# A decoder layer whose first projections run on unscaled x, with the norm's inverse root applied at evacuation

## The edit

- x comes by channel chunks instead of by thirds of the tokens, between the first two weight blocks. Each chunk is multiplied by the norm's weight and rounded (ScalarE), its low part is taken (VectorE), and ba and ka0 accumulate chunk by chunk, before the root is known.
- The squares of the chunks are added by VectorE into two buffers; six matmuls (`sx`) instead of 48 make the sums. The inverse root `rb` multiplies the projections when VectorE evacuates them (`eka`, `eva`, `ekb`), or, per token, the transposed gates and values (`rtok`). These evacuations were ScalarE's before.
- Steps get other times: gate steps (`gt`, `gc`), the small ones (`small`, `lam`) and the bias rows come later; the inverse is cut into five parts, with the evacuations of kb2 and kb3 between them; its final transposes become a step `turn`. The window of x for later stages (`xw`, `hw`) is made by GpSimd.

The core of the diff (left out: buffer placement, semaphore declarations, waits that follow from them, one `gp` buffer instead of two, the transposes of `rb` in step `gt`, the two removed definitions `lower` and `square_x`):

```diff
 
-INV_ROWS = ((1, 12), (12, 20), (20, 26), (26, BLK))
+INV_ROWS = ((1, 12), (12, 20), (20, 26), (26, 28), (28, BLK))
 
...
-        on(s, act=n + 1)
         if s[:2] in ("ka", "va"):
+            on("e" + s, dve=n + 1, act=n + 1.02)
             on(s, dve=n + 1.05)
             on("s" + s, act=n + 1.5)
+        elif s[:2] == "kb":
+            on("e" + s, dve=n + 1, act=n + 1.02)
+        else:
+            on(s, act=n + 1)
...
         if s[:2] == "kb":
-            on("n" + s, pe=n + 1 + 2 * third, act=n + 1.75, pool=n + (2.3 if h in "01" else 3.3))
+            on("n" + s, pe=n + 1.85, act=n + 1.9, pool=n + (2.3 if h in "01" else 3.3))
...
+            on("t" + s, pe=n + 1 + third, act=n + 1.5, dve=n + 1.4)
     for h in range(H):
-        on(f"rows{h}", pe=2 + third * (1 + h // 2), act=2.42 + third * (h // 2))
-    on("small", act=1.2, dve=1.02)
-    on("lam", dve=1.45)
-    on("gt", pe=2, act=2.15, dve=2.04)
-    on("gc", pe=2.6, act=2.75, dve=2.7)
+        on(f"rows{h}", pe=4 + third * (1 + h // 2), act=4.42 + third * (h // 2))
+    on("small", act=2.95, dve=2.75)
+    on("lam", dve=3.3)
+    on("xw", pool=2.0)
+    on("hw", pool=4.5)
+    on("gt", pe=2.55, act=2.65, dve=2.6)
+    on("gc", pe=3.3, act=3.4, dve=3.35)
+    for b in range(NB):
+        on(f"sx{b}", pe=2.01 + 0.01 * b, act=1.95 + 0.01 * b)
...
-        n = first + t // 2
+        n = first + t // 2 + t % 2 * third
...
-    for q, time in enumerate((-0.15, 0.2, 0.9, 1.9)):
+    for q, time in enumerate((0.02, 0.3, 1.02, 1.6, 2.02)):
         on(f"inv{q}", dve=n + time)
+    on("turn", dve=PRE.index("kb3") + 1.03)
...
-        for b in range(NB):
-            sp.dma_start(xT[:, :, thirds(b)], d["xT"][:, :, thirds(b)]).then_inc(x_in[b], 16)
-            if b == 0:
-                sp.dma_start(k.c("ones"), d["consts"][:, slice(*CONST_AT["ones"])]).then_inc(ones_in, 16)
-            if b == 1:
-                with nc.allow_non_contiguous_dma(reason="a few columns"):
-                    sp.dma_start(k.wmix[:, :], d["norm_mix"].rearrange("a (c p) -> p (a c)", p=P)).then_inc(wmix_in, 16)
-        for i in range(2):
-            sp.dma_start(k.raw_w[i][:, :], d["w_pre"][i]).then_inc(k.raw_in[i], 16)
+        sp.dma_start(k.raw_w[0][:, :], d["w_pre"][0]).then_inc(k.raw_in[0], 16)
+        for c in range(KC):
+            sp.dma_start(xT[:, c, :], d["xT"][:, c, :]).then_inc(x_in[c], 16)
+            if c == 1:
+                sp.dma_start(k.raw_w[1][:, :], d["w_pre"][1]).then_inc(k.raw_in[1], 16)
+        sp.dma_start(k.c("ones"), d["consts"][:, slice(*CONST_AT["ones"])]).then_inc(ones_in, 16)
+        sp.wait_ge(lo_ready, 1)
+        sp.dma_start(k.raw_w[0][:, :], d["w_pre"][2]).then_inc(k.raw_in[0], 16)
...
-                if i == 1:
-
-                    pe.wait_ge(x_rooted, NB)
...
-            if i < 2:
-                for half in range(2):
-                    pe.wait_ge(x_low[half], b + 1)
...
-        pe.wait_ge(ones_in, 16)
-        for b in range(NB):
-            for half in range(2):
-                pe.wait_ge(x_squared, 2 * b + half + 1)
-                for c in range(half * HALF, half * HALF + HALF):
-                    ins = pe.matmul(pj[1][:, b, 0:BW], k.c("ones"), x_sq[:, c, thirds(b)], start=(c == 0), stop=(c == KC - 1))
-            ins.then_inc(x_summed, 1)
+        def start(i, kc):
+
+            u, w = slot[PRE[i]][0], slice(kc * P, kc * P + P)
+            if kc == 0:
+                pe.wait_ge(lo_ready, i + 1)
+            if i == 0:
+                pe.wait_ge(x_high, kc + 1)
+                pe.wait_ge(x_low, kc + 1)
+            for b in range(NB):
+                out, H_, L_ = pj[u][:, b, 0:BW], k.hH[:, kc, thirds(b)], k.hL[:, kc, thirds(b)]
+                if i == 0:
+                    pe.matmul(out, hi[0][:, w], H_, start=(kc == 0), stop=False)
+                    ins = pe.matmul(out, hi[0][:, w], L_, start=False, stop=(kc == KC - 1))
+                else:
+                    ins = three(pe, out, (hi[1][:, w], lo[1][:, w]), (H_, L_), kc == 0, kc == KC - 1)
+            if kc == KC - 1:
+                ins.then_inc(slot_done[u], 1)
+
+        for kc in range(KC):
+            start(0, kc)
+            if 2 <= kc <= KC // 2:
+                start(1, kc - 2)
+            if kc >= KC // 2:
+                start(1, kc - 1)
+        start(1, KC - 1)
         for s in orders["pe"]:
             if "/" in s:
-                project(s[:-2], int(s[-1]))
+                if PRE.index(s[:-2]) >= 2:
+                    project(s[:-2], int(s[-1]))
+            elif kind(s) == "sx":
+                b = idx(s)
+                if b == 0:
+                    pe.wait_ge(ones_in, 16)
+                    pe.wait_ge(x_folded, KC - 2)
+                bank, done = take(s, 0)
+                for u in range(2):
+                    ins = pe.matmul(bank[:, 0:BW], k.c("ones"), kst[u][:, thirds(b)], start=(u == 0), stop=(u == 1))
+                ins.then_inc(done, 1)
...
+            elif s == "xw":
+                pool.wait_ge(x_low, KC)
+                pool.wait_ge(x_squared, KC)
+                link(pool.tensor_copy(k.xw[:, :, :], xT[:, :, WIN0:WIN0 + WN]))
+                pool.memset(k.kTa[:, :, T:TP], 0.0).then_inc(x_kept, 1)
+            elif s == "hw":
+                pool.wait_ge(x_ready, NB)
+                link(pool.tensor_tensor(k.hw[:, :, :], k.hH[:, :, HW0:HW0 + HWN].bitcast(F32), k.hL[:, :, HW0:HW0 + HWN].bitcast(F32), ALU.add))
+                pool.tensor_tensor(k.hw[:, :, :], k.hw[:, :, :], repeat(rb[:, HW0:HW0 + HWN], KC), ALU.mult).then_inc(x_window, 1)
...
-        def round_x(b):
-            for half in range(2):
-                a = slice(half * HALF, half * HALF + HALF)
-                act.wait_ge(x_scaled, KC * b + half * HALF + HALF)
-                act.activation(k.hH[:, a, thirds(b)], hx[:, a, thirds(b)], ACT.Copy).then_inc(x_high, 1)
-                if b == NB - 1:
-                    act.activation(k.hw[:, a, :], hx[:, a, HW0:HW0 + HWN], ACT.Copy).then_inc(win, 1)
+                act.activation(sq[q % 2][:, :], src[:, :], ACT.Square).then_inc(squared, 1)
...
+        def high_x(c):
+            act.wait_ge(x_in[c], 16)
+            if c == 0:
+                act.wait_ge(wmix_in, 16)
+            act.activation(k.hH[:, c, :], xT[:, c, :], ACT.Copy, scale=k.wmix[:, c:c + 1]).then_inc(x_high, 1)
+
+        def square_x(c):
+            u = c % 2
+            if c >= 4:
+                act.wait_ge(x_folded, c - 3)
+            act.activation((kst if c < 2 else sq)[u][:, :], xT[:, c, :], ACT.Square).then_inc(x_squared, 1)
...
         high(0)
-        root_x(1)
-        round_x(0)
-        root_x(2)
+        high_x(0)
+        high_x(1)
+        square_x(0)
         high(1)
-        round_x(1)
-        round_x(2)
+        for c in range(2, KC):
+            high_x(c)
+            square_x(c - 1)
+        square_x(KC - 1)
         for s in orders["act"]:
-            if s == PRE[0]:
-                act.wait_ge(zeroed, 3)
             if kind(s) == "high":
                 high(idx(s))
+            elif kind(s) == "sx":
+                b = idx(s)
+                if b == 0:
+                    act.wait_ge(eps_set, 1)
+                bank, q = tp_use[s][0]
+                act.wait_ge(tp_done[bank], q + 1)
+                act.activation(rb[:, thirds(b)], tp[bank][:, 0:BW], ACT.Ln, bias=k.eps[:, 0:1], scale=1.0 / D).then_inc(tp_free[bank], 1)
+                act.wait_ge(tp_free[bank], q + 1)
+                act.activation(rb[:, thirds(b)], rb[:, thirds(b)], ACT.Exp, scale=-0.5).then_inc(x_ready, 1)
+            elif s[0] == "e" and s[1:] in convs:
+                a = accs[s[1:]]
+                R, ch = raw[a % 2], H + convs.index(s[1:])
+                if a >= 2 and convs[a - 2][:2] == "ka":
+                    act.wait_ge(silu_done, a - 1)
+                elif a >= 2:
+                    b0, q0 = tp_use["t" + convs[a - 2]][-1]
+                    act.wait_ge(tp_done[b0], q0 + 1)
+                    act.wait_ge(vs_ready, a - 2 - H + 1)
+                act.wait_ge(raw_made, a + 1)
+                act.activation(k.last_a[:, ch, 0:TA - 1], R[:, SEQ:S0], ACT.Copy)
+                act.activation(k.last_a[:, ch, TA - 1:], R[:, RAW - (TA - 1):RAW], ACT.Copy)
+                act.activation(acc[a % 2][:, 0:OUT], R[:, 0:OUT], ACT.Copy, scale=k.taps_a[:, ch, 0:1]).then_inc(conv_in, 1)
+            elif s[:3] == "ekb":
+                act.wait_ge(keys_made, idx(s) + 1)
+                square(s[1:], kst[idx(s) % 2])
+                act.activation(kst[idx(s) % 2][:, :], kst[idx(s) % 2][:, :], ACT.Copy, scale=k.kw[:, 0:1])
...
-                elif s in convs:
...
-                        act.wait_ge(conv_done, a - 1)
-                    grp = pj[u][:, 2, T - 2 * BW - 8:T - 2 * BW].rearrange("p (g c) -> p g c", g=2)[:, :, 1:TA]
-                    act.activation(k.last_a[:, ch, :].rearrange("p (g c) -> p g c", g=2), grp, ACT.Copy)
```

(126 more changed lines are left out.)

66 lines of the change are left out of this document (7 added, 59 removed).

## The computation

```python
h = rmsnorm(x, norm_mix)              # x * rsqrt(mean(x*x) + 1e-6) * norm_mix
proj = h @ w_in                       # float32
qkv_a, z_a, b_a, a_a, q_b, k_b, v_b, g_a, g_b = jnp.split(proj, split_points(), axis=-1)
qkv_a = jax.nn.silu(causal_dwconv(qkv_a, conv_a_buf, conv_a)[0])     # width 4
q_a, k_a, v_a = split(qkv_a);  q_a, k_a = l2norm(q_a) * DK_A**-0.5, l2norm(k_a)
beta = jax.nn.sigmoid(b_a)
g = -jnp.exp(a_log) * jax.nn.softplus(a_a + dt_bias)
o_a, s_new = gated_delta_chunked(q_a, k_a, v_a, beta, g, s0)
q_b, k_b = rmsnorm(q_b, qnorm_b), rmsnorm(k_b, knorm_b)              # heads of 2 x 64
o_b = diff_attention(q_b, k_all, v_all, q_pos, k_pos, rel_bias, lam)
mixed = jax.nn.sigmoid(g_a) * (o_a @ w_branch[0]) + jax.nn.sigmoid(g_b) * (o_b @ w_branch[1])
x = x + mixed @ w_o
u = causal_dwconv(rmsnorm(x, norm_ffn) @ w_up, conv_f_buf, conv_f)[0] + conv_f_b    # width 3
x = x + (jax.nn.silu(u_gate) * u_val) @ w_down
```

## The kernel as it stood

| | |
|---|---|
| time, median of 3 (lowest to highest) | 651.43 us (649.88 to 651.54) |
| the profiled execution: its time / span of its slowest core | 651.43 us / 649.9 us |
| spans of the 8 cores | 641.0 to 649.9 us |
| busy on the slowest core: PE, DVE, ACT, POOL | 599.1, 292.1, 251.4, 126.1 us |
| chain that ended last, by engine | PE 75%, DVE 10%, ACT 7%, issue 4% |
| prefix matmuls (lines 274 to 276), x1152 | 129.6 + 123.7 + 123.7 us |
| sums of x squared (line 583), x48 | 17.0 us, 517 ns each |
| convolution passes (line 935), x24 | 51.0 us, 2126 ns each |

### Profiler output for the unedited kernel

One profiled execution on the slowest core, in us unless ns is written; L12 is line 12 of the kernel. 1 busy time (PEld: TensorE's weight loads), 2 busy tenths in 40 slices (PEclk: granted clock), 3 DMA queues, 4 the chain that ended last, 5 costly groups with the idle time before them and its releaser, 6 DMA issues.

```text
span 649.9 us, 12277 instructions; the slowest of 8 cores (641.0 to 649.9 us)
## 1 busy us (share of the span) xinstructions
PE 599.1 (92%) x4249; PEld 551.4 (85%) x4249; DVE 292.1 (45%) x556; ACT 251.4 (39%) x562; POOL 126.1 (19%) x90
## 2 busy tenths in 40 slices
PE   0958999599999999989899999999899999999998
PEld 0558898489999999989798999965489989999997
DVE  0286544405335689715334333223653256666500
ACT  2634567565887643224544221131342132222100
POOL 0064133646764133410000002110000000000000
PEclk9989899789999999999999999979899999999999
DMA  7720221111222411458922333960002968888790
GB/s 177 206 76 1 66 82 32 33 34 65 87 76 84 118 70 55 153 156 284 345 88 67 98 98 98 286 240 1 0 3 82 341 208 289 291 289 290 246 310 33
DMA packets 40855, 90.30 MB, mean 139 GB/s; under 512 B 11421, under 2 KB 21197, under 8 KB 40282
## 3 DMA queue, kind: packets, MB, share of 16 engines
q1 hardware_dynamic: 34570, 83.99, 40.4%
q10 hardware_dynamic: 5904, 4.47, 2.1%
q0 software_dynamic: 320, 1.05, 0.5%
HBM read 80.66 MB, written 8.84 MB: 138 GB/s over the span
## 4 chain that ended last, share of the span: by engine, by line
PE 75%; DVE 10%; ACT 7%; issue 4%; DMA 2%; SPq 2%; ACTq 0%; DVEq 0%
PE banks L268 30%; PE banks L274 7%; PE banks L276 7%; PE banks L275 7%; DVE px_acc L935 5%; DMA k_raw_w<-in_w_pre 2%; PE banks L1643 2%; PE banks L568 2%; PE banks L1325 2%; PE banks L1294 2%; PE banks L1281 1%; PE banks L1295 1%; PE banks L1623 1%; DVE hx L924 1%; SPq L458 1%
## 5 line engine op out<-in xcount | busy, mean ns | idle before, releaser
L274 PE MATMUL banks<-k_hH,px_hi 128*128 128x344 f32 x384 | 129.6, 337 | 1.2 <-POOL px_lo L652 1.2
L275 PE MATMUL banks<-k_hL,px_hi 128*128 128x344 f32 x384 | 123.7, 322 | 0.0
L276 PE MATMUL banks<-k_hH,px_lo 128*128 128x344 f32 x384 | 123.7, 322 | 0.0
L268 PE MATMUL banks<-ff_hf,ring 128*128 128x134 f32 x704 | 81.2, 277 | 1.5 <-DVE ff_hf L2000 1.5
L268 PEld LDWEIGHTS banks<-ff_hf,ring 128*128 128x128 f32 x704 | 81.0, 189 | 1.7 <-issue 1.7
L274 PEld LDWEIGHTS banks<-k_hH,px_hi 128*128 128x128 f32 x384 | 73.3, 191 | 3.4 <-issue 2.5
L275 PEld LDWEIGHTS banks<-k_hL,px_hi 128*128 128x128 f32 x384 | 73.2, 191 | 2.1 <-issue 1.2
L276 PEld LDWEIGHTS banks<-k_hH,px_lo 128*128 128x128 f32 x384 | 73.2, 190 | 0.0
L935 DVE SCALAR_TENSOR_TENSOR px_acc<-px_raw,k_taps_a,px_acc 128x1031 f32<-128x1031 f32 x24 | 51.0, 2126 | 36.0 <-ACT px_acc L784 34.4
L652 POOL TENSOR_TENSOR px_lo<-k_raw_w,px_hi 128x1024 fp32r<-128x1024 f32 x16 | 42.3, 2644 | 105.5 <-ACT px_hi L737 105.3
L268 PE MATMUL banks<-k_hw,ring 128*128 128x134 f32 (+1 forms) x448 | 55.6, 279 | 0.1
(11 more groups left out here) (325 smaller groups left out, 965.0 us busy)
## 6 DMA issues: line engine op xcount, KB each, us to landing
ring<-in_w_win SPq DMA_DIRECT2D x88, 512.0 KB, 5.2
k_raw_w<-in_w_pre SPq DMA_DIRECT2D x17, 512.0 KB, 3.5
ring<-in_w_down SPq DMA_DIRECT2D x16, 512.0 KB, 5.0
xT<-in_xT SPq DMA_DIRECT2D x3, 1376.0 KB, 14.8
ring<-in_w_down SPq DMA_DIRECT2D x8, 384.0 KB, 4.3
keys<-px_kst SPq DMA_DIRECT2D x4, 516.0 KB, 2.7
at_kT<-keys SPq DMA_DIRECT2D x1, 2064.0 KB, 10.3
m_rows<-px_m ACTq DMA_DIRECT2D x8, 256.0 KB, 2.2
```

What stands on the lines that cost most here:

```text
L268: ins = pe.matmul(out, k.ring[r][:, c * P:c * P + P], act(a), start=first and n == 0, stop=last and n == len(chunks) - 1)
L274: pe.matmul(out, w[0], a[0], start=start, stop=False)
L275: pe.matmul(out, w[0], a[1], start=False, stop=False)
L276: return pe.matmul(out, w[1], a[0], start=False, stop=stop)
```

## Expected

It took the kernel before as bound first by a chain through all engines, then by TensorE: 651.4 - 25 (start) + 2 (VectorE's new work) + 5 (waits at the inverse) = 633.4 us; predicted 633.5 us, between 624 and 645.

## Measured

Run time went up by 3.0%.

The change made the kernel slower: the ratio to the kernel before is 1.0298, 95% interval 1.0281 to 1.0315, or 670.2 to 671.1 us against 649.9 to 653.1 us. The profiled execution took 671.10 us, its slowest core 669.5 us (666.6 to 669.5 us over the cores).

What follows compares the result with a forecast made beforehand.

Steps and rivals of the forecast that it cites:

- The start: Root taken out of the chain after the last chunk of x: ka1 starts near 38 us instead of 63, 25 us sooner.
- The allowance of 2 us for VectorE's new work: In the key convolutions' loop, VectorE also evacuates, about 1.5 us a key: 23 us of the 25 are left.
- The giving back at the inverse: kb2 and kb3 evacuations behind inverse parts on VectorE: TensorE waits some 4 and 2 to 7 us, likeliest 5 us.
- The stages behind the prefix keep their length: Everything after the prefix was taken as unchanged in time, with no term in the sum.
- The rival that was named: Loaded VectorE holds TensorE about 2 us in nearly all 12 later projections, eating all 25 us: 653 us; slower had 0.04.

## Review

### Why the prediction was wrong

It forecast 633.5 us, faster; the kernel took 670.2 to 671.1 us, slower than the 649.9 to 653.1 us before.

**The main cause, which the sum put at nothing.** The change also moves the steps of every odd tile of 128 tokens, decay sums and key products on TensorE among them, by a third of a projection. The prediction's sum has no term for this stagger. The key products then stand right behind the eight transposes of a va block, which fill both small PSUM banks, and ScalarE empties these only after its part of the next block's evacuation. With the one line that does this put into the kernel before, and nothing else, the time rose from between 651.8 and 655.1 us to 670.8 and 672.9 us; taken out of the changed kernel (with the second buffer for the decay terms that this needs), the time fell from 670.2 to 652.0 us, as much as the kernel before takes: without the stagger the change would have come out even, not slower. In the trace of the changed kernel the stagger is three waits for the bank, 11.0 us, one of 3.6 us for the decay terms, and a granted clock of 0.85 to 0.92 in these blocks: the slowest, of 102 matmuls, took 22.2 us instead of 15.7. TensorE can't take the next projection in the meantime, though its operands are there. The Trainium skill says in "TensorE: Matmul & The Clock Gate", "Step-by-step: what each phase is for", that matmuls stay in program order and only weight loads are pulled ahead; the trace agrees, with 3.88 us of standstill ahead of eight key products while the matmuls of the next projection stood behind them.

**The start: right to 1 to 3 us, on the slowest core.** The forecast had ka1 (the second key's projection) start 25 us sooner, at 38 us, and 23 us left of this behind the last ka sum. ka1 started at 40.7 us instead of 64.6, 23.9 us sooner, and the last ka sum came 23.0 us sooner. That 38 was 2.7 us too early comes from a later last chunk (low part ready at 29.7 us instead of 28.6) and from the sums of squares, which were counted as six matmuls of 0.30 us and are twelve. That exactly 23 us were left is in part luck of the core: on the other seven cores the last ka sum had been at 120.3 to 122.9 us before, not at 127.4, so their gain was 16 to 19 us. The allowance of 2 us for VectorE's new work was never measured alone.

**The giving back at the inverse: 5 us in the sum, 13 us measured.** The prediction had VectorE evacuate kb2 and kb3 only behind rows of the inverse, named waits of 4 and of 2 to 7 us ahead of their two sums, and took 5 us of these as likely. The stretch from the va3 to the vb0 transposes took 57.5 us instead of 44.3. Both keys did stand behind rows of the inverse. The sum of kb2 was not waited for, as TensorE had fallen behind by itself; kb3 cost 4.6 us, 1.2 ahead of its sum and 3.4 for the weights of vb1, which ScalarE rounds behind kb3's squares. Two things had no term: the change had put the kb sums right ahead of a projection that needs the same PSUM slot (waits of 2.6 and 1.4 us), and with all these waits the granted clock was 0.94 in the mean instead of 1.00, some 4 us. With the stagger undone TensorE comes sooner, and the wait ahead of the sum of kb3 was 4.1 to 4.8 us, the stretch 59 to 61 us.

**A third queue behind it, hidden by the second.** With the keys evacuated earlier and the kb sums put back, in the kernel with the stagger, the stretch went back to 44.9 us, but the next one, from vb0 to vb1, grew from 12.2 to 23.3 us, and the time didn't fall. VectorE's list holds the evacuation of the transposed values behind the end of the inverse, which ends 54 to 58 us after it began however the keys are placed. With the stagger undone as well, the kernel took 653.3 us, and TensorE stood still for 14.7 us ahead of vb1's transposes. With the evacuation of these values given to ScalarE that wait went, and the cores at a clock of 0.97 to 0.98 ended at 629.0 to 633.9 us, 11 to 14 us sooner than the same cores of the kernel before.

**"The stages behind the prefix keep their length": wrong by 6.7 us.** On core 1, 2.5 us came ahead of the mixer and 4.2 us behind. About 1.6 us of the first is a matter of parity: the three new sums make 45 uses of the two small banks out of 42, so that the last transposes lie in the bank which the mixer wants first; with only their bank changed, the way from vb3's transposes to the mixer fell from 5.1 to 3.6 us. The rest wasn't explained.

**The rival that was named** (VectorE's evacuations hold TensorE by 2 us in nearly every later projection, 653 us) was not the way it happened. With the stagger undone and the evacuations still on VectorE, a va block took 16.0 to 16.3 us against 15.7; that this kernel's 652.0 us lie near the rival's 653 is chance. From va0 on, VectorE was late for TensorE only where the inverse runs.

So 633.5 us is near what the new start is worth if little behind it is lost: with the stagger undone, the keys earlier, the values on ScalarE and the last bank changed, none of which touches the start, cores at a clock of 0.97 to 0.98 ended at 626.9 to 632.3 us in six executions. The slowest core of the chip set 644.8 us at best, so 633.5 us for the whole chip was not reached. The error was to cost the operations that the diff adds and removes and to pass over the numbers in its table of steps.

### What to carry to other kernels

Where every engine works off a fixed list, a changed position is a change of its own: for each moved step, ask which buffer it takes, who frees that buffer, and what that engine does first. A step that needs a bank should not follow directly on the step that filled all banks, unless the engine that empties them is free to do so. When a wait is removed and the time stays, look for the same engine's next step in its queue before calling the engine saturated.

### What the runs showed of the hardware

The three convolution passes of one key took 8.0 us on core 1 of before and 6.0 us on core 0 in the same execution, with the same program. Single passes took 1.30 us or about 3.25 us. On core 1 a key then took 14.2 to 14.4 us where core 0 took 13.0 to 13.1, and the last ka sum came 6.1 us after core 0's, of the 8.6 us by which the core ended later. The Trainium skill, "SBUF — State Buffer", "Who interferes with whom", says that a VectorE instruction with both inputs in SBUF contends with GpSimd's reads; the long passes fit that, but no run here took GpSimd's work away.

A short standstill can cost nearly twice its length. In the changed kernel, behind waits of 3.6 to 3.9 us the granted clock fell to its lower level, 1.2 GHz: eight key products took 1.7 to 2.0 us instead of 1.05, and the projection's matmuls came 0.29 us apart instead of 0.16. The three blocks with such a wait lost 1.8 to 2.9 us by the clock on top of it. It does not follow every time: with the stagger put into the kernel before, a wait of 3.58 us on core 0 left the clock of its block at 1.00, while a wait of 3.01 us in the next block was followed by the lower level (0.92 over the block).
